# A gated delta rule stage: the tiles of one head beside the recurrence of the head before

**Trace summary.** One profiled execution on the slowest core, in us unless ns is written; L12 is line 12 of the kernel. 1 busy time (PEld: TensorE's weight loads), 2 busy tenths in 40 slices (PEclk: granted clock), 3 DMA queues, 4 the chain that ended last, 5 costly groups with the idle time before them and its releaser, 6 DMA issues. The chain is left out here.

```text
span 7418.4 us, 54996 instructions
## 1 busy us (share of the span) xinstructions
PE 5752.0 (78%) x20581; PEld 3234.0 (44%) x20581; DVE 2622.8 (35%) x5578; ACT 1201.1 (16%) x2352; POOL 591.8 (8%) x607
## 2 busy tenths in 40 slices
PE   6957586687666866989867777777788967899998
PEld 2433232333332322545336565566544545554443
DVE  0053111102511111000016666666624876444333
ACT  0042000102300010000013333333300123100000
POOL 0000000000000000000001111111100011112111
PEclk9968688897778887999977777777779988999999
DMA  5112376221126735221210000000034356997775
GB/s 176 68 38 71 138 313 276 82 97 46 55 93 249 302 137 191 84 101 64 96 29 18 20 20 20 20 18 20 14 119 101 94 152 186 265 253 263 280 281 195
DMA packets 448602, 936.14 MB, mean 126 GB/s; under 512 B 58193, under 2 KB 231249, under 8 KB 426065
## 3 DMA queue, kind: packets, MB, share of 16 engines
q1 hardware_dynamic: 382274, 769.03, 30.7%
q0 software_dynamic: 41472, 151.01, 6.0%
q10 hardware_dynamic: 24592, 12.58, 0.6%
HBM read 881.13 MB, written 152.06 MB: 139 GB/s over the span
## 5 line engine op out<-in xcount | busy, mean ns | idle before, releaser
L293 PE MATMUL PS<-HT,W 128*128 128x512 f32 x1792 | 798.1, 606 | 95.7 <-PEq L109 95.7
L2668 PE MATMUL PS<-HT,UT 128*128 128x384 f32 x2048 | 686.1, 496 | 13.2 <-DVE UT L2800 13.2
L2700 PE MATMUL PS<-W,room 128*128 128x512 f32 x1536 | 661.1, 593 | 3.3 <-DVE room L2881 3.3
L293 PEld LDWEIGHTS PS<-HT,W 128*128 128x128 f32 x1792 | 347.9, 195 | 527.1 <-issue 525.6
L315 DVE COPY stage<-PS 128x512 f32<-128x512 f32 (+1 forms) x102 | 63.5, 622 | 1389.5 <-PE PS L293 955.6
L2668 PEld LDWEIGHTS PS<-HT,UT 128*128 128x128 f32 x2048 | 397.6, 196 | 287.7 <-issue 20.9
L1128 PE MATMUL PS<-W,XT 128*64 128x512 f32 x1536 | 402.0, 683 | 145.3 <-issue 145.3
L2700 PEld LDWEIGHTS PS<-W,room 128*128 128x128 f32 x1536 | 292.4, 190 | 371.9 <-issue 371.9
L290 PE MATMUL PS<-W,HT 128*128 128x512 f32 x896 | 393.3, 602 | 35.1 <-PEq L109 35.1
L230 PE MATMUL PS<-ident,xn 128*128 128x128 f32 x240 | 50.5, 378 | 321.4 <-DVE xn L215 321.4
L326 ACT ACTIVATE stage<-PS 128x512 f32<-128x512 f32 x102 | 70.8, 695 | 1393.0 <-PE PS L293 953.4
(11 more groups left out here) (495 smaller groups left out, 8874.9 us busy)
## 6 DMA issues: line engine op xcount, KB each, us to landing
W<-in_w_exp_gate SPq DMA_DIRECT2D x96, 1024.0 KB
W<-in_w_exp_up SPq DMA_DIRECT2D x96, 1024.0 KB
WD<-in_w_exp_down SPq DMA_DIRECT2D x96, 1024.0 KB
W<-in_w_in SPq DMA_DIRECT2D x42, 2048.0 KB
W<-in_expert_u SPq DMA_DIRECT2D x512, 128.0 KB, 8.3
W<-in_expert_v SPq DMA_DIRECT2D x32, 2048.0 KB, 9.1
XB<-XS SPq DMA_DIRECT2D x48, 512.0 KB, 11.9
YS<-YB SPq DMA_DIRECT2D x48, 512.0 KB, 11.4
```

The costliest lines, as they stand in the source:

```text
L293: t = pe.matmul(ps, c.W[n][:, d, m * P:(m + 1) * P], h[:, d, 0:width], start=(d == 0), stop=(d == ND - 1))
L2668: t = pe.matmul(c.PS[e % 2][:, 0:self.DENSE], self.UT[e % self.AHEAD][:, d, :], c.HT[:, d, P:S], start=(d == 0), stop=(d == ND - 1))
L2700: t = pe.matmul(c.PS[2 * tt + col][:], self.GE[n % 3][:, q, (tt - 1) * P:tt * P], self.V[n % 2][:, q, col * BANK:(col + 1) * BANK], start= ...
```

**Old kernel.**

| | us |
|---|---|
| median of 3 runs | 7425.61 |
| lowest and highest | 7420.59, 7431.84 |
| the profiled execution | 7420.15 |
| its span | 7418.4 |

**Computes.**

```python
def _gdn_chunked(q, k, v, g, beta, s0):
    ...
    gc = jnp.cumsum(g, axis=-1)
    decay = jnp.where(incl, jnp.exp(jnp.where(incl, diff, 0.0)), 0.0)
    kb = k * beta[..., None]
    m = jnp.where(strict, jnp.einsum('bhnid,bhnjd->bhnij', kb, k) * decay, 0.0)
    a = m + jnp.eye(CHUNK, dtype=m.dtype)
    rhs = jnp.concatenate([v * beta[..., None], kb * jnp.exp(gc)[..., None]], axis=-1)
    sol = lax.linalg.triangular_solve(a, rhs, left_side=True, lower=True, unit_diagonal=True)
    u, w = sol[..., :dv], sol[..., dv:]
    qk = jnp.einsum('bhnid,bhnjd->bhnij', q, k) * decay
    q_dec = q * jnp.exp(gc)[..., None]
    k_dec = k * jnp.exp(gc[..., -1:] - gc)[..., None]
    tot = jnp.exp(gc[..., -1])

    def step(S, xs):
        u_c, w_c, qd_c, kd_c, qk_c, tot_c = xs
        v_new = u_c - jnp.einsum('bhcd,bhdv->bhcv', w_c, S)
        o_c = jnp.einsum('bhcd,bhdv->bhcv', qd_c, S) + jnp.einsum('bhij,bhjv->bhiv', qk_c, v_new)
        S = tot_c[..., None, None] * S + jnp.einsum('bhcd,bhcv->bhdv', kd_c, v_new)
        return S, o_c
...
def _gdn_branch(qkv, gate, ab, conv_w, a_log, dt_bias, norm_w, s0):
    qkv = jax.nn.silu(_short_conv(qkv, conv_w)).astype(f32)
    q = _l2norm(_heads(q, A_HEADS)) * (A_DK ** -0.5)
    k = _l2norm(_heads(k, A_HEADS))
    ...
    o = _rmsnorm(o, norm_w) * jax.nn.silu(_heads(gate.astype(f32), A_HEADS))
```

**Change tried.** The turns become nine. In turn h three parts of the delta branch run side by side from the start: the recurrence, norm and gating of head h-1 (`late_*`), the tiles of head h, now two in flight in three rounds, and the preparation of head h+1; the linear attention of head h runs beside them. What is handed from part to part exists twice, chosen by h % 2. The room for the second set is the residual's (`c.X`, 2 MB), which is stored to memory ahead of the turns and loaded again behind them. The recurrence uses one PSUM bank for both directions instead of four, with one semaphore for both where there were two. In the preparation the three norms run one after another, where the queries' and the keys' ran side by side.

```diff
-SLOTS = 3
+SLOTS = 2
...
-        self.CV = sb(c, st, "CV", [P, 3, L1 + L2])
+        self.CV = sb(c, st, "CV", [P, 2, L1 + L2])
+        self.VV = [sb(c, st, "VV", [P, L1 + L2]) for _ in range(2)]
...
-        self.QN, self.KN = sb(c, st, "QN", [P, S]), sb(c, st, "KN", [P, SC])
+        spare = c.X[:].rearrange("p i d -> p (i d)")
+        self.QN = [sb(c, st, "QN", [P, S])[:] for _ in range(2)]
+        self.KN = [sb(c, st, "KN", [P, SC])[:], spare[:, 6 * BANK:6 * BANK + SC]]
         self.OT = c.PS[7]
-        self.WU = [c.W[0][:, i, :].rearrange("p (a f) -> p a f", a=4) for i in range(NA)]
-        self.KD = [c.W[1][:, i, 0:2 * P].rearrange("p (a f) -> p a f", a=2) for i in range(NA)]
-        self.QD = [c.W[2][:, i, 0:2 * P].rearrange("p (a f) -> p a f", a=2) for i in range(NT)]
-        self.QK = [c.W[2][:, i, 2 * P:4 * P].rearrange("p (a f) -> p a f", a=2) for i in range(NT)]
-        self.TS = sb(c, st, "TS", [P, NA, 2, 2])
+        self.KROWS = [[c.W[0][:, i, :] for i in range(NA)], [spare[:, i * BANK:(i + 1) * BANK] for i in range(NA)]]
+        self.WU = [[x.rearrange("p (a f) -> p a f", a=4) for x in rows] for rows in self.KROWS]
+        two = lambda x: x.rearrange("p (a f) -> p a f", a=2)
+        kd, qd, qk = (sb(c, st, n, [P, k, 2, P]) for n, k in (("KD1", NA), ("QD1", NT), ("QK1", NT)))
+        self.KD = [[two(c.W[1][:, i, 0:2 * P]) for i in range(NA)], [kd[:, i] for i in range(NA)]]
+        self.QD = [[two(c.W[2][:, i, 0:2 * P]) for i in range(NT)], [qd[:, i] for i in range(NT)]]
+        self.QK = [[two(c.W[2][:, i, 2 * P:4 * P]) for i in range(NT)], [qk[:, i] for i in range(NT)]]
+        self.TS = [sb(c, st, "TS", [P, NA, 2, 2]) for _ in range(2)]
...
-            big = [sb(c, st, "work", [P, 4, P])[:] if j < 2 or k == 2 else c.W[3][:, k * 2 + j - 2, :]
+            big = [sb(c, st, "work", [P, 4, P])[:] if j < 2 else c.W[3][:, k * 2 + j - 2, :]
...
-        self.VN = [sb(c, st, "VN", [P, P]) for _ in range(2)]
+        self.VN = [[sb(c, st, "VN", [P, P]) for _ in range(2)] for _ in range(2)]
...
-    def prepare_vector(self, h, alone):
-        (_, tq), (_, tk) = self.norm_places()
-        yield from self.convolve_vector(h, (0, 1), p.scaled, p.convolved)
-        yield from self.until_tiles("vector", alone)
-        if not alone:
-            self.tiles_passed(v)
-
-        def queries_and_context():
-            yield from column_norm_vector(c, self.nq, p.silued, self.QN, self.main(0), c.PS[4], tq, S, 1, at=2)
-            v.tensor_scalar(self.QN[:], self.QN[:], DK ** -0.5, None, ALU.mult)
-            yield from column_norm_vector(c, self.nq, p.silued, self.KN[:, S:SC], self.context(1), c.PS[4], tq, CTX, 1,
-                                          base=1, at=2)
-
-        yield from in_turns([queries_and_context(),
-                             column_norm_vector(c, self.nk, p.silued, self.KN[:, 0:S], self.main(1), c.PS[5], tk, S, 1,
-                                                at=2),
-                             self.convolve_vector(h, (2,), p.scaled_v, p.convolved_v)])
-
+    def prepare_vector(self, h):
         c, v, p = self.c, self.c.v, self.p
+        _, tmp = self.norm_places()
+        QN, KN, VV = self.QN[h % 2], self.KN[h % 2], self.VV[h % 2]
+        q, k = self.CV[:, 0, :], self.CV[:, 1, :]
+        yield from idle(6)
         v.wait_ge(p.in_landed, 16 * 5)
+        yield from self.convolve_vector(h, (0, 1), (q, k), p.scaled, p.convolved)
+
+        def norms():
+            yield from column_norm_vector(c, self.nq, p.silued, QN, self.main(q), c.PS[3], tmp, S, 1, at=2)
+            v.tensor_scalar(QN, QN, DK ** -0.5, None, ALU.mult)
+            yield from column_norm_vector(c, self.nq, p.silued, KN[:, S:SC], self.context(k), c.PS[3], tmp, CTX, 1, base=1,
+                                          at=2)
+            yield from column_norm_vector(c, self.nq, p.silued, KN[:, 0:S], self.main(k), c.PS[3], tmp, S, 1, base=2, at=2)
+
+        yield from in_turns([norms(), self.convolve_vector(h, (2,), (VV,), p.scaled_v, p.convolved_v)])
+
...
-    def head_vector(self, h):
-        c, v, s = self.c, self.c.v, self.s
-        tile = self.tile_vector(h)
+    def tiles_of(self, tile):
         yield from in_turns([self.tiles(tile, slot) for slot in range(SLOTS)])
-        self.done.add("vector")
+
+    def late_vector(self, h):
+        c, v, s, p = self.c, self.c.v, self.s, h % 2
+        WU, TS = self.WU[p], self.TS[p]
         for d in range(2):
             t = v.memset(self.ST[d][0][:], 0.0)
         t.then_inc(s.zeroed, 1)
         for k in range(NCH):
+            v.wait_ge(s.probed, k + 1)
             for d in range(2):
                 i, half = ORDER[d][k]
                 lo, hi = half * CHUNK, (half + 1) * CHUNK
-                v.wait_ge(s.probed[d], k + 1)
+                if k > OUT_FROM + 1:
+                    v.wait_ge(s.mixed[d], k - OUT_FROM - 1)
+                t = v.tensor_tensor(self.VN[d][k % 2][lo:hi, :], WU[i][lo:hi, 2 + d, :],
+                                    c.PS[2][lo:hi, d * P:(d + 1) * P], ALU.subtract)
+            t.then_inc(s.fresh, 1)
+            yield
+            v.wait_ge(s.updated, 2 * k + 2)
+            for d in range(2):
+                i, half = ORDER[d][k]
                 if k > OUT_FROM:
                     v.wait_ge(s.mixed[d], k - OUT_FROM)
-                v.tensor_tensor(self.VN[d][lo:hi, :], self.WU[i][lo:hi, 2 + d, :], c.PS[2 * d][lo:hi, 0:P],
-                                ALU.subtract).then_inc(s.fresh[d], 1)
-            yield
-            for d in range(2):
-                i, half = ORDER[d][k]
-                cur, nxt = self.ST[d][k % 2], self.ST[d][1 - k % 2]
-                v.wait_ge(s.updated[d], k + 1)
-                if k >= OUT_FROM:
-                    v.wait_ge(s.mixed[d], k - OUT_FROM + 1)
-                v.scalar_tensor_tensor(out=nxt[:], in0=cur[:], scalar=self.TS[:, i, d, half:half + 1],
-                                       in1=c.PS[2 * d + 1][:, 0:P], op0=ALU.mult, op1=ALU.add).then_inc(s.carried[d], 1)
-            yield
-        ot, ya = c.W[0][:, 0, :], c.W[0][:, 1, :]
-        yield from column_norm_vector(c, self.norm, s.mixed[1], ot, self.OT, c.PS[0], [c.W[3][:, j, :] for j in (1, 2, 3)],
-                                      S, at=NCH - OUT_FROM)
+                t = v.scalar_tensor_tensor(out=self.ST[d][1 - k % 2][:], in0=self.ST[d][k % 2][:],
+                                           scalar=TS[:, i, d, half:half + 1], in1=c.PS[2][:, (2 + d) * P:(3 + d) * P],
+                                           op0=ALU.mult, op1=ALU.add)
+            t.then_inc(s.carried, 1)
+            yield
+        ot, ya, sq, *tmp = self.KROWS[p]
+        yield from column_norm_vector(c, self.norm, s.mixed[1], ot, self.OT, c.PS[2], tmp, S, at=NCH - OUT_FROM)
         v.wait_ge(s.gated, 1)
         v.scalar_tensor_tensor(out=ya, in0=ot, scalar=self.NW[:], in1=self.GA[:], op0=ALU.mult,
                                op1=ALU.mult).then_inc(s.ya_made, 1)
 
-    def head_scalar(self, h):
+    def late_scalar(self, h):
         c, a, s = self.c, self.c.a, self.s
-        tile = self.tile_scalar(h)
-        yield from in_turns([self.tiles(tile, slot) for slot in range(SLOTS)])
-        self.done.add("scalar")
+        ot, ya, sq, *tmp = self.KROWS[h % 2]
+        yield from idle(2 * NCH)
         a.wait_ge(s.ga_landed, 16)
         a.activation(self.GA[:], self.GA[:], ACT.Silu).then_inc(s.gated, 1)
-        yield from idle(2 * NCH)
-        a.wait_ge(s.carried[0], NCH)
-        a.wait_ge(s.carried[1], NCH)
-        yield from column_norm_scalar(c, self.norm, s.mixed[1], self.OT, c.W[3][:, 0, :],
-                                      [c.W[3][:, j, :] for j in (2, 3)], S, at=NCH - OUT_FROM)
-
-    def head_gp(self, h):
-        tile = self.tile_gp(h)
-        yield from in_turns([self.tiles(tile, slot) for slot in range(SLOTS)])
-
-    def head_pe(self, h):
-        c, pe, s = self.c, self.c.pe, self.s
-        tile = self.tile_pe(h)
-        yield from in_turns([self.tiles(tile, slot) for slot in range(SLOTS)])
-        self.done.add("pe")
+        a.wait_ge(s.carried, NCH)
+        yield from column_norm_scalar(c, self.norm, s.mixed[1], self.OT, sq, tmp[1:], S, at=NCH - OUT_FROM)
+
+    def late_pe(self, h):
+        c, pe, s, p = self.c, self.c.pe, self.s, h % 2
+        WU, KD, QD, QK = self.WU[p], self.KD[p], self.QD[p], self.QK[p]
         pe.wait_ge(s.zeroed, 1)
-        for k in range(SLOTS):
-            pe.wait_ge(*self.sc[k].at("wu", NA // SLOTS - 1))
-            pe.wait_ge(*self.po[k].at("nl5", NA // SLOTS - 1))
         first = True
         for k in range(NCH):
+            if k:
+                pe.wait_ge(s.carried, k)
             for d in range(2):
                 i, half = ORDER[d][k]
                 lo, hi = half * CHUNK, (half + 1) * CHUNK
-                if k:
-                    pe.wait_ge(s.carried[d], k)
```

(196 more changed lines are left out.)

14 lines of the change are left out of this document (removed).

**Outcome.** The kernel needs nearly the same time, 0.26% less.

| | before, us | after, us |
|---|---|---|
| median of 20 runs | 7432.23 | 7411.43 |
| lowest and highest | 7419.54, 7441.89 | 7392.06, 7423.93 |
| the profiled execution | 7420.15 | 7409.87 |
| its span | 7418.4 | 7407.8 |

The ratio is 0.9974, 95% interval 0.9968 to 0.998: faster by 20.8 us. (The medians stand beside each other from 20 runs each; the first table had three of them.)

The account below looks back on a forecast made before the run. The prediction took latency to bound the turn: eight turns at 184 us less 23, plus 68 and 20, make 1537 us against 1554, 17 us gained. It forecast 7409 us, range 7310 to 7510.

Parts of the forecast that it names:

- a turn 10 us shorter: Whole head turn: recurrence laid beside tiles, three rounds of two tiles, 184 us against 194.3.
- That the turn is bound by latency: Head turn before: neither TensorE nor VectorE is full over it, so latency bounds its 194.3 us.
- The rounds: Tile rounds of a turn: middle some 54 us, last, nearly alone, 40, then 4 us of barrier.
- a level with nothing beside it: One level of the tiles, two in flight and nothing beside them: 3.5 to 4 us.
- one beside the linear recurrence: One level with two tiles beside the linear recurrence: 5.6 us, against 7.7 with three.
- The first round: First tile round, now holding everything: 77 us of VectorE busy time, engines waiting in fixed order, estimated 86 us.
- The ninth turn: Added turn after the eight, recurrence and norm alone: about 68 us more.
- The edges of the turns: First turn, having no recurrence, gives back some 23 us of the ninth turn's cost.
- 1554 and 1517 (without the copy): All head turns: 1554 us before; after, eight at 184 less 23, plus 68, the copy's 20 left out.
- The copy of the residual: Residual to memory and back around the turns: 2 MB each way, 9.1 us per transfer, about 20 us exposed.
- The strongest way to the other side: Crowded first round nearly as slow as its parts in a row (100 us): turn 198 us, kernel about 7520 us.

**Why the prediction came out as it did.**

The forecast was 7409 us, by a turn 10 us shorter, a ninth turn, and a copy of the residual to memory and back; measured were 7411.4, 20.8 less than before (ratio 0.9974, interval 0.9968 to 0.998).

**The main cause.** The recurrence of a head was moved from behind its tiles to beside the next head's. With this alone undone, by running it ahead of the tiles with nothing beside it, the kernel after takes 7660 us, some 250 more: a turn then takes 221.9 us in place of 184.3. What made so large an effect come out as a gain of 21 us is first the number of tiles in flight. With two in flight in place of three and nothing else changed, the kernel before takes 7566.7 us, 140 more, 17.4 us a turn. On top of that, the rest of the change takes off 161, and the difference is the 21. Within these 161 lies a second price: the two directions of the recurrence now share one PSUM bank and one set of semaphores. With the preparation begun later, which by itself makes the kernel 7467.9 us, giving each direction its own bank and semaphores takes off 113, to 7354.7 us. That is some 50 us below the kernel after.

**That the turn is bound by latency, not by an engine's work: right.** TensorE was busy for 144 us and VectorE for 125 of a 196 us stretch before, and the recurrence alone, in the ninth turn, runs at a granted clock of 0.51. Running the recurrence ahead of the tiles, and running two tiles in place of three, do the same work in another order, and cost 250 and 140 us.

**The rounds: right within a few us.** A middle round of 54 us was forecast, and 56.3 measured; a last round of 40 and a barrier of 4, and 38.4 measured for both together; a level with nothing beside it 3.5 to 4 us, and 3.3 measured; one beside the linear recurrence 5.6, and 6.2 measured. That the turn came out at 184.3 us where 184 was forecast is luck in part: the first two rounds took 3.6 and 2.3 us more than forecast, and the last with its barrier 5.6 less.

**The first round: its size right (86 forecast, 89.6 measured), its reason not.** The forecast took it from VectorE's busy time, 77 us, and waits in a fixed order. VectorE was busy for 68 us there. When the preparation, 16 us of VectorE's work, was moved out of it, the round fell by 5 us and the two others rose by 15, and the kernel took 7468 us. When the two directions of the recurrence were then given a PSUM bank and semaphores each, with the same work on VectorE, the round fell from 85.0 to 73.3 us and the kernel to 7354.7. From the first to the last update of the state it was 73.4 and then 61.6 us, and the rest of the round 10 us both times. So the chain of the recurrence sets the pace of the first round, and the step of the prediction that failed is that it has no term for the merging of banks, and so puts it at nothing. The granted clock of the round rose with the shorter chain, from 0.70 to 0.84, and its share in the 11.7 us was not told apart; in the ninth turn the chain fell from 56.6 to 43.2 us at clocks of 0.51 and 0.53. In one bank the update of the second direction waits until TensorE has ended the first's, and one semaphore stands for both; the step with outputs went from 4.50 us before to 5.42. How much of the 113 us is the bank's and how much the shared semaphores' was not told apart. The two updates come from different halves of the rows (64 rows each). The Trainium skill, in "PSUM — Partial Sum Buffer", section "PSUM bank collisions raise a hardware error", says that different row tiles may not write one bank at the same time and that software has to keep them apart; the kernel after keeps them apart by a wait, and the trace shows it in every step of the ninth turn: the second load of weights waits 0.35 us for the first update's matmul. No run here let the two meet.

**The ninth turn: 68 forecast, 70.4 measured, by two errors that cancel, which is luck.** The stretch that it was read from held the preparation and the end of the linear attention too. In the last turn of before, without the preparation, the recurrence took 49.4 us and its norm and barrier 12.0, so 61.4 and not 68. In one bank the recurrence takes 56.6 and the rest of the turn 13.8. With a bank for each direction the work of that turn, norm included, takes 54 us in place of 68.

**The edges of the turns: 23 us forecast to be given back by the first turn, which has no recurrence, and 27.7 measured** (156.6 against 184.3). That the eighth turn has no preparation was left out on both sides: it saves 6 us in the kernel after, and 12 in the last turn of before, so the turns were 1545 us and became 1511, where 1554 and 1517 (without the copy) were counted. The difference, 34 against 37, is nearly the same.

**The copy of the residual: 20 us forecast, about 10 measured.** Ahead of the turns 9.1 us were added. Of these about 4.5 are a later arrival of the first inputs behind the store (VectorE idle 11.0 us before its first convolution in place of 6.5). The other 4.6 lie in the preparation itself, 29.6 us from its first convolution to the first gates in place of 25.0; its norms now run one after another, for which the forecast had no term. Behind the turns 5.6 us were added, as the first matmul waits for weights queued behind the residual. The 2 MB landed in 8.0 us there, and less than that was exposed; why was not tested.

**The strongest way to the other side,** a first round as slow as its two parts in a row, 100 us, did not come: 89.6. That the forecast of the whole time lies within 3 us of the measured one is more than its terms can carry: its stated range was 200 us wide, and several of its misses cancel.

**What to carry to other kernels.**

Before two chains are laid side by side, ask what each of them must give up for it: here three tiles in flight became two, and that price, 140 us, was seven eighths of the 161 us that the rest of the change earned on top of it. When a serial chain is put beside other work in a fixed order of issue, the chain's own step is what matters, more than the summed work: count what its buffers and semaphores add to one step before merging them, and read that step in a stretch where it runs alone. And do not read the price of a part from a stretch that holds others as well.

**What the runs showed of the hardware.**

The recurrence with nothing beside it ran at a mean granted clock of 0.51 to 0.53, so nearly all at the lower of the clock's two levels (0.5, 1.2 GHz). In the first round of the kernel after, with other matmuls beside it, the mean was 0.73, a mix of stretches at the lower level and at the upper one (1.0, 2.4 GHz). The clock fell in a stretch in which TensorE was busy for 5.6 of 8 us, was 0.50 in the next, where it was busy for 3.0, and stood at 1.00 again near the round's end:

```profile
4085.00:4093.00 8.00, 5.55 (x26) 4.64 (x26) 4.62 (x15) 7.58 (x16) 0.17 (x1) 0.75 0.24 53
4093.00:4101.00 8.00, 3.00 (x12) 1.82 (x11) 7.97 (x12) 1.74 (x2) 8.00 (x7) 0.50 0.00 0
...
4157.00:4165.00 8.00, 7.80 (x81) 6.16 (x79) 7.90 (x13) 5.65 (x11) 0.00 (x0) 1.00 0.01 2
```

So the overlap gave the faster clock to a part of the recurrence's matmuls. Its update (L2120, four matmuls) took 1.64 us in the ninth turn; in a first round it took 1.03 us at one place, and 1.64 again some 6 us later:

```profile
4128.01 1.03 PE L2120 MATMUL PS<-VN,W 64*128 64x128 f32 x4
...
4134.37 1.64 PE L2120 MATMUL PS<-VN,W 64*128 64x128 f32 x4 [2.42 <-DVE VN L2070]
```
